# A hybrid decoder step: attention products and row transposes moved behind the value pages of the fourth unit

**Profiler page.** The page is one execution under the profiler, slowest core; times in us unless marked ns, Lnnn a source line. Parts: engine busy times, 40 slices in busy tenths (PEclk is TensorE's granted clock), DMA queues, the critical chain, the costliest instruction groups (busy, mean ns, idle before and its releaser), DMA issues.

```text
span 2250.9 us, 50063 instructions
## 1 busy us (share of the span) xinstructions
PE 2230.6 (99%) x19882; PEld 2188.1 (97%) x19882; DVE 1621.4 (72%) x2083; ACT 859.8 (38%) x1209; POOL 165.1 (7%) x203
## 2 busy tenths in 40 slices
PE   8999999999999999999999999999999999999998
PEld 7999999999999999999999999999999999999998
DVE  6769999999974888757567567567566566576574
ACT  5324444434354324334234234234243243243245
POOL 2011111111123130000000000000000000000003
PEclk9999999999999999999999999999999999999999
DMA  7468999999965341433434334333333433433423
GB/s 249 105 198 280 341 334 343 339 342 323 334 211 195 125 119 57 122 113 104 119 97 120 112 102 121 102 112 111 104 116 98 121 112 85 139 94 101 130 86 114
DMA packets 387438, 367.52 MB, mean 163 GB/s; under 512 B 14387, under 2 KB 350676, under 8 KB 386692
## 3 DMA queue, kind: packets, MB, share of 16 engines
q1 hardware_dynamic: 360132, 293.80, 42.5%
q0 software_dynamic: 18608, 67.64, 8.2%
q10 hardware_dynamic: 8608, 4.79, 0.7%
HBM read 353.24 MB, written 12.94 MB: 163 GB/s over the span
## 4 chain that ended last, share of the span: by engine, by line
PE 94%; DVE 2%; ACT 1%; DMA 1%; SPq 0%; issue 0%; DVEq 0%; ACTq 0%
PE PS L2125 40%; PE PS L2129 20%; PE PS L2619 9%; PE PS L2618 9%; PE PS L2617 9%; PE PS L2323 2%; PE PS L2350 1%; PE PS L2371 1%; PE PS L2526 1%; DVE XL L1395 0%; DMA XT<-in_x_prompt 0%; DVE WL L1352 0%; PE PS L2361 0%; DMA VR<-in_cache_v 0%; PE PS L2675 0%
## 5 line engine op out<-in xcount | busy, mean ns | idle before, releaser
L1190 ACT ACTIVATE WH<-RAW 128x1024 fp32r<-128x1024 f32 x293 | 305.0, 1057 | 676.6 <-PE PS L2129 519.4
L1829 DVE TENSOR_TENSOR WL<-RAW,WH 128x1024 fp32r<-128x1024 f32 x293 | 358.1, 1222 | 131.0 <-ACT WH L1190 127.7
L2125 PE MATMUL PS<-HH,WH 128*128 128x260 f32 x2016 | 405.9, 282 | 0.4 <-DVE WL L1829 0.4
L2129 PE MATMUL PS<-HH,WL 128*128 128x260 f32 x2016 | 404.9, 282 | 0.0
L2125 PE MATMUL PS<-HL,WH 128*128 128x260 f32 x2016 | 404.4, 282 | 0.0
L2125 PE MATMUL PS<-XH,WH 128*128 128x260 f32 x1920 | 396.6, 288 | 4.9 <-DVE XL L1395 4.5
L2129 PE MATMUL PS<-XH,WL 128*128 128x260 f32 x1920 | 386.3, 283 | 0.0
L2125 PE MATMUL PS<-XL,WH 128*128 128x260 f32 x1920 | 385.9, 282 | 0.0
L1932 DVE TENSOR_TENSOR A<-A,PS 128x520 f32<-128x520 f32 x252 | 174.8, 695 | 257.4 <-PE PS L2129 256.7
L2125 PEld LDWEIGHTS PS<-XH,WH 128*128 128x128 f32 x1920 | 295.7, 188 | 16.2 <-issue 8.8
L2125 PEld LDWEIGHTS PS<-HL,WH 128*128 128x128 f32 x2016 | 311.2, 188 | 0.0
(11 more groups left out here) (371 smaller groups left out, 3127.1 us busy)
## 6 DMA issues: line engine op xcount, KB each, us to landing
KR<-in_cache_k POOLq DMA_DIRECT2D x128, 512.0 KB, 6.0
VR<-in_cache_v SPq DMA_DIRECT2D x128, 512.0 KB, 5.9
RAW<-in_w_up SPq DMA_DIRECT2D x128, 512.0 KB, 4.1
RAW<-in_w_down SPq DMA_DIRECT2D x128, 512.0 KB, 4.5
RAW<-in_w_in SPq DMA_DIRECT2D x77, 512.0 KB, 7.5
RAW<-in_w_out SPq DMA_DIRECT2D x32, 512.0 KB, 6.0
TMP<-in_w_up SPq DMA_DIRECT2D x30, 512.0 KB, 5.9
xT_spill<-A SPq DMA_DIRECT2D x1, 4160.0 KB, 15.6
```

Source lines behind the costliest of these rows:

```text
L1190: nc.scalar.activation(RING_H[SLOT[i]], RB[b], ACT.Copy).then_inc(f_hi, 1)
L1829: V.tensor_tensor(RING_L[SLOT[i]], RB[op_block(i)], RING_H[SLOT[i]].bitcast(F32), ALU.subtract).then_inc(f_lo, 1)
L2125: mm(dsts[c], wh(k), x[:, k, c * HT:(c + 1) * HT], start=first and n == 0 and x is xh, stop=False)
L2129: ins = mm(dsts[c], wl(k), xh[:, k, c * HT:(c + 1) * HT], start=False, stop=last and n == len(kts) - 1)
```

**Timings so far.**

- time, median of 3 runs: 2251.68 us (2251.54 to 2253.72)
- profiled execution, its own time: 2252.5 us
- its span, first to last instruction: 2250.9 us
- PE matmul busy: 99%
- PE weight loads busy: 97%
- DVE busy, whole span: 72%
- ACT busy, whole span: 38%
- mixing steps 1 to 7, each: 64.7 us

**Reference program.**

```
xn = rms_norm(x);  z = xn @ w_in           # columns: q | k | v | forget logits | lru x | lru gate
att = softmax(q k^T / sqrt(128) + sums of log forget values, causal) @ v     # 8 heads of 128
xc = causal_conv(xl)                       # width 4
a  = exp(-8 softplus(-lambda) sigmoid(xc @ wa + ba));  i = sigmoid(xc @ wx + bx)
h_t = a_t h_{t-1} + sqrt(1 - a_t^2) i_t xc_t;  lru = gelu(gl) * h
x = x + concat(rms_norm(att), rms_norm(lru)) @ w_out
x = x + relu(rms_norm(x) @ w_up)^2 @ w_down;  y = rms_norm(x)
```

**Modification.**

`attend_and_rows` moves from place (2, 27) to place (3, 21), where it stands behind value pages 8 to 11. On ScalarE the copy `attended(i - 1)` moves from ahead of the `XW` copies to behind `split_hi(U_L + 4)`, ahead of the copies to ktok and vtok. This holds in steps 1 to 7; step 0 has no such product. No instruction is added or removed.

```
                 if head:
                     rows_out(tile_wait(U_L + 1, 2 * i), vT, VS, i)
                     split_hi(U_L + 3, 2 * i)
-                if prev:
+                if prev and not head:
                     attended(i - 1)
                 if head:
                     slot = tile_wait(U_L + 2, 2 * i)
...
                     split_hi(U_L + 4, 2 * i)
 
+                    if prev:
+                        attended(i - 1)
                     for tr, tok, ready, stored, bank, dst in ((ktr_ps, ktok, ktok_ready, k_out, 5, new_k_p),
...
                     extra[0, 15] = queries_and_maximum
                     extra[0, 21] = lambda: max_all(i)
                     extra[1, 5] = head_scores
-                    extra[2, 27] = attend_and_rows
+                    extra[3, 21] = attend_and_rows
```

**After the run.** The kernel needs nearly the same time, 0.44% more.

The changed kernel takes 2261.91 us (median of 6 runs, 2261.39 to 2262.67), the kernel before 2251.96 us in the same comparison (6 runs, 2251.49 to 2253.76): 9.95 us slower, ratio 1.0044 with a 95% interval of 1.0034 to 1.0054. The profiled execution has a span of 2261.1 us (own time 2262.67), against 2250.9 (2252.5).

A forecast was written before the change was run, and what follows sets the result against it. PE was taken to bound the kernel, busy in 99% of the span; 5.27 us of waits in steps 1 to 7 plus 3.95 behind step 7 gave 9.22 on 2251.68, so 2260.9, range 2256.9 to 2264.0 (forecast's own range 2259.5 to 2262.0).

The forecast's parts named there:

- The moved block: On PE, attend_and_rows costs 3.03 us, taken from unit q = 2 and put into unit q = 3; net 0 per step.
- The wait at unit q = 3: In steps 1 to 7 PE waits there for VectorE's weight split: 1.82 us in step 1, 5.27 in all seven.
- The list of seven waits of PE: Expected sign: PE waits on DVE WL L1352 of some 5 us in seven pieces, the first 1.8.
- The last step: In step 7 ScalarE's XH copies queue behind the attention rows' copy; Gelu and the next unit on PE start 3.95 us later.
- A + 5.10: A is the block's start in its new place; ScalarE's attention and token copies end, and XH copies start, 5.10 us later.
- The drain of about 1380 ns: At Gelu's table load in the last step, the skill page's estimate would be 1.38 us more, 5.3 instead of 3.95.
- The value pages at (3, 21): Rival: value pages for the earlier page product of unit q = 3 land late, 3 us in all, 2263.9; chance 0.10.
- The clock: Rival: TensorE's clock falls to 1.2 GHz behind a wait; 10 us at that level cost 5 us, 2265.9; chance 0.02.
- the other rivals: Only the ends count, 2257.5, 0.06; last step hides it, 2257.0 to 2258.3, 0.08; not slower, 2251.0, 0.06; Gelu-load pause, 2262.2, 0.01.

The follow-up runs named there:

- the place between the units: Against the kernel before, the block stands behind the last matmul of unit q = 2, ahead of unit q = 3, with the change's ScalarE order: 2251.45 us against 2251.89.
- XH copies first: The change, but in step 7 ScalarE writes its seven XH copies ahead of the attention rows' copy: 2258.02 us, 6.1 above the kernel before.
- step 7 alone: The kernel before with the change made in step 7 only, steps 1 to 6 as before: 2256.11 us, 4.2 above the kernel before.
- a mend: The change with the weights of unit q = 3 split earlier in steps 1 to 7, on ScalarE and VectorE: 2260.33 us, 8.4 above the kernel before.

**Why the prediction was right.**

**The size.** Forecast 2260.9 and 9.22 us of loss; measured 2261.91 and 9.95. The profile splits it into 5.95 for the steps (5.27 forecast) and 4.03 behind step 7 (3.95 forecast).

**The moved block.** Forecast 3.03 us in the new place as in the old. It takes 503.62 - 500.25 - 0.24 = 3.13 there. The tenth more lies in the row of the products (500.25 to 502.51), and the page products ahead no longer pay an exit of a tenth (the second pair behind a block follows after 0.34 instead of 0.24). Pages and block together take 503.62 - 498.39 = 5.23: no saving and no cost, as taken.

**The wait at unit q = 3.** The mechanism, the place and the reason why it adds up are shown: the wait's row names L1354, VectorE's wait for the maximum has kept its 1.02 us, and the place between the units, with the same work six pairs (1.4 us) further on, costs nothing. The term was mis-sized by the restart. The delay of the first pair came as forecast, 0.59 for 0.58 in step 5. But behind a wait the second pair follows the first after 0.34 us, not 0.24 (490.28 to 490.62), so each wait costs 0.1 more than that delay; losses of 0.57 to 0.59 became 0.65 to 0.69 in four of the seven steps and 1.82 became 1.90. The forecast for step 7 was 0.50 and it cost 0.24: in the trace of before VectorE had waited 0.24 there for a key page (at 608.55), which made its split late, and in this one it did not. The two other traces that change step 7 in the same way, with XH copies first and with step 7 alone, also show 0.24, so it is the slack read from the one trace of before that was too small. Step 3 cost 1.12 instead of 0.63, with two such waits of 0.3 in it. That these two errors, 0.26 and 0.49, go against each other is luck. The list of seven waits of PE is six in the trace: in step 7 the first pair is late by 0.17, which its predecessor's row covers.

**The last step.** Forecast: XH at A + 5.10, Gelu 3.95 later, all of it passed on. Measured: XH 5.19 behind the block (635.72 - 630.53), Gelu 4.04 later against the gates, PE 4.03. That this is ScalarE's queue is shown by the run that turns it around. The drain of about 1380 ns that the Trainium skill, "ScalarE: Activation LUTs", section "What ACT_TABLE_LOAD costs", adds to a table load is again not seen: the copies end at 635.72 + 4.45 = 640.17, the load starts at 640.18 and Gelu at 641.48, 0.02 behind its end.

**The rivals.** The value pages at (3, 21) were not late: there is no wait for VR in steps 1 to 7. The 0.68 us for a value page come in the next stage, in one trace; whether the change makes it late was not settled, since none of the other traces with the change in step 7 shows it. The clock did not fall in this execution (1.00 in the row of step 5, mean 0.998 as before). Its chance of 0.02 was low all the same: it fell behind a wait of PE in three of the twelve profiled executions of the experiments, behind waits of 1.77 and 0.98 us, and one of the three falls cost 1.6 us. Nothing supports the other rivals. On the way, the prediction did not list Gelu's own release of the banks among PE's waits behind step 7; it lies within the 4.03. And it said nothing of how little room VectorE's key pages have (0.8 us for page 12 and 0.2 for page 13 in step 5), which came to light only when a mend was tried.

**What to carry to other kernels.**

Where one engine has no idle time, a move of its own work is judged by the deadlines that pass over it: list what the engine waits for at each boundary between the old and the new place, with its slack (here 1.26 and 2.5 us for 3.03 moved), and ask whether the engine that is late waits for the moved one somewhere in the loop, for then each round pays again. On an in-order engine that waits for the moved work, everything behind the wait moves too, so read its peeled first and last rounds apart; here the last round had a 4.5 us block behind the wait and cost 4.2 us, against 5.5 for the six rounds ahead of it. An instruction between a load's issue and its use may be all that hides the load, so a split that is brought forward can cost more than the wait it mends.

**What the runs showed of the hardware.**

A matmul group that had to wait restarts with a distance of 0.34 us between its first two pairs instead of 0.24, and the first 0.17 us of a wait are covered by the row of the pair before. So a wait with an idle row of 0.42 us cost 0.68. Where the loss of an engine this full is sought, distances between starts show it and idle rows do not.

The granted clock of TensorE can fall to its lower level behind a wait of under 2 us: after one of 1.77 us, and after two of about 1 us that stood 2 us apart, in three profiled executions; in others the same waits left it at 1.00. At the lower level pairs of 128x260 matmuls followed every 0.43 us instead of 0.24.

A page of 512 KB landed after 7.1 to 7.8 us with the DMA engines at 0.99 to 1.00 of their time, and with 5.87 instead of 7.99 us from issue to use of page 12 VectorE waited for a key page in each of the seven steps.
